# Nine weight slots in turn for the experts, the norms and the output projection by token half, and the first expert's gate product ahead of its up product

**Trace summary.** The page is one execution under the profiler, slowest core; times in us unless marked ns, Lnnn a source line. Parts: engine busy times, 40 slices in busy tenths (PEclk is TensorE's granted clock), DMA queues, the critical chain, the costliest instruction groups (busy, mean ns, idle before and its releaser), DMA issues.

```text
span 885.6 us, 11117 instructions
## 1 busy us (share of the span) xinstructions
PE 802.8 (91%) x4464; PEld 466.3 (53%) x4464; DVE 273.4 (31%) x779; ACT 172.0 (19%) x408; POOL 56.2 (6%) x49
## 2 busy tenths in 40 slices
PE   6999999899999999996569999999899999998662
PEld 5887478746444443443238768555644344434331
DVE  2465955615321111211114134332621111111104
ACT  2443131402110100110012125541210011101002
POOL 1020120201100000000004000000200000000001
PEclk9999999999999999998889999999999999999777
DMA  9954223376497999999999620118999699999991
GB/s 311 385 197 175 96 96 126 136 289 249 149 387 280 335 364 395 392 396 392 393 396 361 238 95 24 73 48 321 403 342 379 249 356 390 395 395 392 397 390 52
DMA packets 108990, 248.85 MB, mean 281 GB/s; under 512 B 4936, under 2 KB 7568, under 8 KB 108944
## 3 DMA queue, kind: packets, MB, share of 16 engines
q1 hardware_dynamic: 103808, 241.18, 73.6%
q0 software_dynamic: 1456, 5.26, 1.7%
q10 hardware_dynamic: 3680, 1.77, 0.8%
HBM read 247.13 MB, written 1.06 MB: 280 GB/s over the span
## 4 chain that ended last, share of the span: by engine, by line
PE 72%; DMA 10%; DVE 7%; SPq 6%; issue 2%; ACT 1%; POOL 1%; ACTq 0%; POOLq 0%; PEldq 0%; DVEq 0%
PE bank L889 17%; PE bank L574 16%; DMA ring<-in_moe_w_up 8%; PE bank L921 7%; SPq L463 6%; PE bank L871 5%; PE bank L931 4%; PE bank L1161 3%; PE bank L825 3%; DMA ring<-in_moe_w_down 2%; PE bank L1149 2%; PE bank L583 2%; PE bank L947 1%; PE bank L548 1%; PE bank L554 1%
## 5 line engine op out<-in xcount | busy, mean ns | idle before, releaser
L1207 ACT ACTIVATE arena<-bank 128x512 f32<-128x512 f32 (+6 forms) x154 | 71.7, 471 | 528.1 <-PE bank L889 164.1
L889 PE MATMUL bank<-ring,arena 128*64 128x512 f32 x704 | 155.1, 594 | 2.3 <-DMA ring<-in_moe_w_up 2.3
L574 PE MATMUL bank<-xT,ring 128*128 128x256 f32 x640 | 142.7, 381 | 0.4 <-ACT xT L1207 0.3
L574 PEld LDWEIGHTS bank<-xT,ring 128*128 128x128 f32 x640 | 120.2, 190 | 18.2 <-issue 2.4
L889 PEld LDWEIGHTS bank<-ring,arena 128*64 128x64 f32 x704 | 50.3, 137 | 99.7 <-issue 98.2
L947 PE MATMUL bank<-ring,arena 128*32 128x256 f32 x512 | 43.3, 512 | 36.5 <-DMA ring<-in_moe_w_up 32.1
L921 PE MATMUL bank<-ring,arena 128*64 128x512 f32 x320 | 72.7, 596 | 0.0
L1944 DVE COPY arena<-bank 64x512 f32<-64x512 f32 x24 | 16.7, 694 | 134.3 <-PE bank L921 134.3
L871 PEld LDWEIGHTS bank<-arena,xN 128*128 128x128 f32 x448 | 53.0, 192 | 6.6 <-issue 4.8
L2161 POOL TENSOR_TENSOR xN<-xN,arena 128x512 f32<-128x512 f32 x14 | 19.9, 1432 | 575.4 <-DVE xN L1766 575.4
L871 PE MATMUL bank<-arena,xN 128*128 128x128 f32 x448 | 54.4, 275 | 1.4 <-ACT arena L1207 1.4
(11 more groups left out here) (231 smaller groups left out, 757.6 us busy)
## 6 DMA issues: line engine op xcount, KB each, us to landing
ring<-in_moe_w_gate SPq DMA_DIRECT2D x30, 2048.0 KB, 14.3
ring<-in_moe_w_up SPq DMA_DIRECT2D x30, 2048.0 KB, 16.1
ring<-in_moe_w_down SPq DMA_DIRECT2D x28, 2048.0 KB, 17.8
ring<-in_a_w_in SPq DMA_DIRECT2D x7, 2048.0 KB, 20.4
ring<-in_b_w_kv SPq DMA_DIRECT2D x4, 2048.0 KB, 21.4
ring<-in_a_w_out SPq DMA_DIRECT2D x2, 2048.0 KB, 8.0
arena<-in_moe_w_gate SPq DMA_DIRECT2D x2, 2048.0 KB, 8.6
arena<-in_moe_w_up SPq DMA_DIRECT2D x2, 2048.0 KB, 14.8
```

The costliest lines, as they stand in the source:

```text
L574: last = pe.matmul(ps(name, i)[:, 0:T], slot(n)[:, kc, ct * P:(ct + 1) * P], xT[:, kc, :], start=kc == 0, stop=kc == KC - 1)
L889: last = pe.matmul(GU[par][64 * half:64 * half + 64, :], xeT[:, kc, par * CAP:(par + 1) * CAP], w[:, :, kc, 256 * half:256 * half + 256], ...
L1207: return act.activation(out_, in_, f, **kw)
```

**Starting point.**

| | us |
|---|---|
| median of 3 runs | 893.57 (889.86 to 894.18) |
| profiled execution, its own time | 887.88 |
| its span in the trace | 885.6 |
| TensorE matmul busy | 802.8 (91%) |
| VectorE busy | 273.4 (31%) |
| ScalarE busy | 172.0 (19%) |
| moved by DMA | 248.85 MB, mean 281 GB/s |

**Computes.**

```python
def grouped_moe(x, router_w, router_b, w_gate, w_up, w_down):
...
    for e in range(N_EXPERTS):
        h = jax.nn.silu(x @ w_gate[e]) * (x @ w_up[e])
        y = y + gate[..., e:e + 1] * (h @ w_down[e])
    return y

def reference(...):
...
    for l in range(DEPTH):
        if l < N_A_LAYERS:
            h = gated_deltanet_mixer(x, a_w_in[l], a_conv[l], a_A_log[l], a_dt_bias[l], a_norm_w[l], a_w_out[l])
        else:
...
            h = diff_attention_mixer(x, k_sh, v_sh, dist_bias, b_w_q[j], b_lambda[j], b_subln_w[j], b_w_out[j], lambda_init_for(l))
        x = layer_norm(DN_ALPHA * x + h, ln_w[l, 0], ln_b[l, 0])
        y = grouped_moe(x, router_w, router_b, moe_w_gate[l], moe_w_up[l], moe_w_down[l])
        x = layer_norm(DN_ALPHA * x + y, ln_w[l, 1], ln_b[l, 1])
    return x
```

**Modification.** The ring and the three arena slots become one pool of nine slots in the arena. A table that is worked out when the program is built (`home`) gives each load its slot: from expert 3 on, the next load takes the slot whose content is used up first, that of expert 2 included. The load that follows the first expert's gate matrix waits for the gate product alone, which is now made ahead of the up product as 16 products of 256 columns each. TensorE's loop over the middle pairs is written out. In layer 0 the heads are normed, turned and projected for token half 0 first, then for half 1. After both mixers the layer norm, the transposes and the logits go by token half too. The squares for the heads' norm are summed by ScalarE as it makes them, and the parts of the heads' norm are shared out anew among VectorE and GpSimd.

```diff
...
-        ring = sb("ring", [P, RING, SLOT])
...
-        arena = sb("arena", [P, 19456])
+        arena = sb("arena", [P, 7168 + POOL * SLOT])
...
-        ovw = view(7168, 3, SLOT)
+        pool9 = view(7168, POOL, SLOT)
+        ovw = pool9[:, 0:3, :]
...
+        home, held, times = {}, [None] * POOL, [0] * POOL
+        previous = {}
+        def settle(key, s):
+            times[s] += 1
+            home[key], previous[key], held[s] = (s, 16 * times[s]), held[s], key
+        def settle_experts(layer, gate0, gate1, down0, down1):
+            fixed = {0: gate0, 1: gate1, OWN: (1, 2)}
+            for e in (0, 1, OWN):
+                for part, s in zip("gu", sorted(fixed[e])):
+                    settle((layer, part, e), s)
+            for e, s in ((0, down0), (1, down1), (OWN, 0)):
+                settle((layer, "d", e), s)
+            used = []
+            for e in range(0, NE, 2):
+                used += [(layer, "g", 0), (layer, "u", 0)] if e == 0 else []
+                used += [(layer, "g", e + 1), (layer, "u", e + 1), (layer, "d", e)]
+                used += [(layer, "g", e + 2), (layer, "u", e + 2)] if e + 2 < NE else []
+                used += [(layer, "d", e + 1)] if e + 1 != SPARE else []
+            later = iter(used)
+            for e in range(FIXED - 1, NE):
+                pair = sorted(home[next(later)][0] for _ in range(2))
+                for part, s in zip("gu", pair):
+                    settle((layer, part, e), s)
+                if e > FIXED:
+                    settle((layer, "d", e - 1), home[next(later)][0])
+            settle((layer, "d", NE - 1), home[next(later)][0])
+            return used
+        for n in range(10):
+            settle(n, 3 + n % RING)
+        used = settle_experts(0, (home[4][0], home[5][0]), (home[6][0], home[7][0]), home[8][0], home[9][0])
+        left = sorted(range(3, POOL), key=lambda s: used.index(held[s]))
+        for j in range(8):
+            settle(BASE_B + j, left[j % RING])
+        at_b = [home[BASE_B + j][0] for j in range(8)]
+        settle_experts(1, (at_b[2], at_b[3]), (at_b[4], at_b[5]), at_b[6], at_b[7])
+        def after_load(eng, key):
+            s, count = home[key]
+            eng.wait_ge(slot_loaded[s], count)
+        def slot(key, k=KC):
+            return pool9[:, home[key][0], :].rearrange("p (k n) -> p k n", k=k)
+        def gate_and_up(layer, e):
+            a, b = home[layer, "g", e][0], home[layer, "u", e][0]
+            return pool9[:, a:b + 1:b - a, :].rearrange("p s (k n) -> p s k n", k=KC)
...
+            def wait_free(key):
+                last = previous[key]
+                if last is None:
+                    return
+                if not isinstance(last, int):
+                    layer, part, e = last
+                    if part == "g" and e == 0:
+                        sp.wait_ge(moe_sems[layer]["first_gate"], 1)
+                    else:
+                        sp.wait_ge(moe_sems[layer]["down_done" if part == "d" else "gu_done"], e + 1)
...
+                both(0)
                 if layer == 0:
-                    first_use(1, 0, 1)
+                    both(1)
                     for i in range(2):
                         wait_emptied(sp, "o1", i)
                 else:
                     wait_full(sp, "av", 2 * HB - 1)
-                own_expert(0, 1, ld_own_gu)
-                own_expert(1, 2, ld_own_gu)
+                both(OWN)
                 for i in range(4):
                     wait_full(sp, "oTb" if layer else "oTa", i)
                 spare_down(0, oN[:, :, :])
                 if layer == 1:
-                    first_use(1, 0, 1)
-                first_use(0, 2)
-                first_use(1, 2)
+                    both(1)
+                expert_load(layer, "d", 0)
+                expert_load(layer, "d", 1)
                 if layer == 0:
                     for i in range(4):
                         wait_full(sp, "ya", i)
-                    sp.wait_ge(Sm["first_normed"], 2)
-                    sp.wait_ge(Sm["o_normed"], 2)
-                own_expert(2, 0, ld_own_down)
+                    sp.wait_ge(Sm["first_normed"], 1)
+                    sp.wait_ge(Sm["o_normed"], 3)
+                expert_load(layer, "d", OWN)
                 wait_full(sp, f"lg{layer}")
                 spare_down(1, xTh)
-                first_use(3, 0, 1)
+                both(SPARE)
...
+                both(FIXED)
+                for e in range(FIXED + 1, NE):
+                    both(e)
+                    expert_load(layer, "d", e - 1)
+                expert_load(layer, "d", NE - 1)
...
-            def project_out(base, src, oname):
...
-            project_out(BASE_A + 8, oT, "a")
+            def turn_heads_a(tt):
+                for i in (2 * tt, 2 * tt + 1):
+                    if i == 0:
+                        pe.wait_ge(Sm["first_normed"], 1)
+                    else:
+                        pe.wait_ge(Sm["o_normed"], i)
+                    transposes("oTa", i, [oN[:, tt, kc * P:(kc + 1) * P] for kc in range(4 * (i % 2), 4 * (i % 2) + 4)])
+            def out_a(i):
+                tt, n = i // 2, i % 2
+                after_load(pe, 8 + n)
+                for kc in range(KC):
+                    if kc % 4 == 0:
+                        wait_emptied(pe, "oTa", 2 * tt + kc // 4)
+                    last = pe.matmul(ps("ya", i)[:, :], oT[:, kc, tt * P:(tt + 1) * P], slot(8 + n)[:, kc, :],
+                                     start=False, stop=kc == KC - 1)
+                last.then_inc(full[where["ya", i][0]], 1)
+            def logits(layer, tt):
...
+            turn_heads_a(0)
+            residual("ya", (0, 1))
+            out_a(0)
+            turn_heads_a(1)
+            out_a(1)
+            residual("ya", (2, 3))
+            out_a(2)
+            turn_x(1, 0)
+            out_a(3)
+            logits(0, 0)
+            before_fill(pe, "xT1", 3)
+            stay_warm(2, 7)
+            turn_x(1, 1)
+            logits(0, 1)
...
+                    if e == 0:
+                        for part in range(2):
+                            for kc in range(KC):
+                                for half in range(2):
+                                    last = pe.matmul(GU[0][64 * half:64 * half + 64, 256 * part:256 * part + 256], xeT[:, kc, 0:CAP],
+                                                     w[:, part, kc, 256 * half:256 * half + 256], start=kc == 0, stop=kc == KC - 1)
+                            last.then_inc(s["gu_done" if part else "first_gate"], 1)
+                        return
...
                 two_experts(0, first=True)
-                two_experts(1)
-                with pe.Fori(2, GROUPS - 2) as pair:
+                for pair in range(1, GROUPS - 2):
...
+            for i in range(3):
                 half_out(i, 1)
+            turn_x(3, 0)
+            half_out(3, 1)
+            logits(1, 0)
+            before_fill(pe, "xT3", 3)
+            stay_warm(2, 7)
+            turn_x(3, 1)
+            logits(1, 1)
...
             squares(0)
+            roots(0)
             for i in range(2):
                 new_v1(i)
-            roots(0)
+            take_heads_a(0)
             squares(1)
             roots(1)
-            for i in (0, 2):
-                wait_full(act, "oTa", i)
-                emptied(go(oT[:, 2 * i:2 * i + 2, :], ps("oTa", i).rearrange("p (a b) -> p a b", a=2), ACT.Copy), "oTa", i)
-            layer_norm(0, "ya")
+            take_heads_a(2)
+            for tt in range(TT):
+                norm_left(0, "ya", tt)
+                xT_left(1, tt)
...
+                if r in (0, 2):
+                    for tt in range(TT):
+                        stats(tt, 0)
+                        stats(tt, 1)
+                        scales(tt)
+                        normalise(tt)
+                        xT_right(r + 1, tt)
+                        if tt == 0:
+                            dve.wait_ge(ld_lnp, 32 * (r + 1))
+                            wait_full(dve, f"xT{r + 1}", 0)
+                            for n in range(2):
+                                weigh(y, 0, n)
+                    wait_full(dve, f"xT{r + 1}", 2)
+                    return
...
```

More of the change, by code:

```diff
@@ L371, in build @@
         ld_first = sem("ld_first")
-        ld_own_gu, ld_own_down, ld_spare = sem("ld_own_gu"), sem("ld_own_down"), sem("ld_spare")
-        ring_loaded = [sem(f"ring{s}_loaded") for s in range(RING)]
+        ld_spare = sem("ld_spare")
+        slot_loaded = [sem(f"slot{s}_loaded") for s in range(POOL)]
         dve_step, act_step, pool_step = sem("dve_step"), sem("act_step"), sem("pool_step")
@@ L422, in _ @@
         def _(sp):
[L423 to L436, removed]
-                else:
-                    n -= BASE_B
-                    last = (("q", 3), ("k", 3), ("v", 1), ("q2", 3), ("k2", 3), ("v2", 1), ("yb", 2), ("yb", 3))[n]
-                    wait_full(sp, *last)
+            def wait_free(key):
```

(146 more changed lines are left out.)

208 lines of the change are left out of this document (78 added, 130 removed).

**Estimate beforehand.** The prediction took the kernel to be bound, where the change acts, by expert weight transfers. Its terms, 24 + 3.5 + 6 = 33.5 us off 893.6, gave 860 us, range 849 to 874.

**Outcome.** Faster: a run takes 2.9% less time than it did.

| | before | after |
|---|---|---|
| median | 891.72 us (4 runs, 889.21 to 894.18) | 865.95 us (4 runs, 864.16 to 868.09) |
| profiled execution, its own time | 887.88 us | 865.80 us |
| its span | 885.6 us | 863.8 us |
| TensorE matmul busy | 802.8 us | 797.2 us |
| moved by DMA, mean | 248.85 MB, 281 GB/s | 248.91 MB, 288 GB/s |

The ratio after/before is 0.971 (95% interval 0.967 to 0.975), 25.8 us less between the medians. The bytes are the same and TensorE's work nearly so; the bytes go earlier.

The account below looks back on a forecast made before the run.

Parts of the forecast that it names:

- 24 us for transfers that no longer run dry in the expert stages: Expert stages, both layers: nine slots in turn remove the dry stretches, about 12 us per layer, 24 us for both.
- 3.5 us for the first expert's gate slot: First expert, layer 0 only: its gate product alone frees its slot half a product earlier, 3.5 us.
- 6 us for the token halves: Layer 0, output projection to first expert's product (49.8 us) and the wait ahead: shrink by 6 us; little in layer 1.
- The main cause: Expert stages: TensorE waits at the end for weights not moved in earlier dry stretches; nine slots in turn mend this, 24 us.
- my count of slot releases finds no dry stretch left: Expert stages with nine slots: slot releases counted against 5.3 us a load leave no stretch where transfers run dry.
- That layer 1 would gain nothing: First expert's early gate slot in layer 1: not counted, since the queue should still be busy with loads ahead of the experts.
- The way to a slower end: Small instructions from split halves and unrolled TensorE loop stall, transfers as slow in sum: near 900 us; slower by over 0.5%, chance 0.04.

**Why the prediction was right, and where its sum went wrong.**

The prediction was 860 us, from three terms: 24 us for transfers that no longer run dry in the expert stages, 3.5 us for the first expert's gate slot, 6 us for the token halves. Measured were 865.95 us, 25.8 us less than before instead of 33.5.

**The main cause is as predicted: nine slots in turn keep the expert weights coming, and the end of each expert stage is set by them.** Before, the transfers fell to 241 GB/s in 280 to 300 us of the span and to 248 in 680 to 700, for want of a free slot; after, both stretches show 392. The expert stage of layer 0 became 11.2 us shorter, and from the end of attention to the last scatter of layer 1 9.9 us. With all else of the change kept (and the issue order of expert 5 mended), going back from nine slots to six cost 24.7 us (860.1 to 884.8), and the slow stretches came back with 259 and 225 GB/s. The SyncE queue then issued the up matrix of the last expert of layer 0 193.1 us after the first expert's product began, instead of 178.5.

**The step that failed is "my count of slot releases finds no dry stretch left".** The count seems to have taken for granted that whichever slot comes free is loaded at once. But the SyncE queue issues in program order and waits at each load, and the change sorts the two slots of a pair by number. For expert 5 that puts the matrix whose slot is released at 258 us ahead of the one whose slot is free at about 251. Nothing is issued from 243.1 to 258.2 us, transfers worth 4.6 us are lost; in layer 1 it happens again (329 GB/s in 640 to 660 us against 386 with the order mended, (386 - 329)/386 x 20 = 3.0 us). Issuing the other one first took the dry stretch away and brought the last up matrix of layer 0 out 4.8 us earlier. The time was 860.1 us, 5.9 us less than the change's 865.95 and 3.1 less than the 863.2 of the changed kernel run again; by the stages of the traces it is 3.5 us. These are sizes near the spread between runs, and the two kernels were not run side by side. So the term of 24 us came out at about 21 in the traces (11.2 + 9.9).

**That the kernel with this order mended takes the 860 us that were predicted is in part luck.** Beside its own runs of the kernel before (892.97 us) it takes 32.9 us less, against 33.5 predicted. 24.7 of them go with the three slots; with six slots the early gate slot shows nothing (the last up matrix of layer 0 at 193.1 us, at 192.8 before), so its share is most likely in the 24.7 too, against 24 + 3.5 = 27.5 counted. The other 8.2 would then be the halves and what goes with them, against 6. The two errors go opposite ways.

**The early gate slot, counted as 3.5 us, did not show in the change.** The dry stretch that follows is ended by expert 2's product, whatever time the transfers began: with the products made together again, the stage was 218.5 us against 218.7, and the last up matrix was issued 183.2 us after the first expert's product against 183.3. With the order mended the split brings that matrix out 3.2 us earlier; it is worth 2.3 us in the stage and 5.1 us by the medians, nearly all of it in layer 0. That layer 1 would gain nothing, since its queue is still busy then, was right: 257.3 us without the split, 257.1 with it, and the transfers ran at 407 GB/s in the 14 us around the start of its experts' products.

**The token halves, counted as 6 us, are worth that or a little more, but not in the profiled execution.** The way from the delta rule's first `o` product to the first expert's product was 71.9 us before, 65.4 us in a second profile of the change, 73.1 us with the halves undone. In the first profile of the change it was 68.7 us, since TensorE's clock was at half over the ranks and the gather (2.4 of the 3.3 us lie in these pieces); and the stages ahead of it, which the change hardly touches, took 1.9 us longer than in the profile before. That is why the experts start only 1.3 us earlier there. By the medians undoing the halves cost 9.5 us, and the two profiled executions differ by 7.4. The estimate of 6 us was not added up from rows and had no term for the clock.

"TensorE: Matmul & The Clock Gate" of the Trainium skill, section "What's actually happening", says that the gate has two levels and is set by how busy the engine has been of late. This case's traces agree on the two levels: the same two products of the last residual took 0.95 us at the one and 1.89 us at the other. What sets the level was not tried here.

**The way to a slower end, that the small instructions and the written-out loop stall TensorE, did not come.** The changed kernel has 4504 matmul records against 4464 and is busy 797.2 us against 802.8; a pair of experts takes 28.86 us with the loop and 28.87 us without it (309.99 to 338.85 us of the span before, 308.72 to 337.59 after, from the gate and up product of expert 6 to that of expert 8).

**What to carry to other kernels.**

Where a stage ends on transfers, look for the stretches earlier in it where the rate falls below the saturated one: what was not moved there was paid at the end here, and the deeper pool of slots bought it back only until the next dry stretch. When slots of different release times share one issuing queue, issue in the order in which they come free; a single pair the wrong way round cost 4.6 us of transfers in layer 0 and about 3 us in layer 1. And count an early release only if nothing behind it waits for something that does not move: the half product freed its slot 3.5 us sooner, and a later wait took all of it back.

**What the runs showed of the hardware.**

Nearly the same code reached the delta rule's first `o` product at 157.4 to 163.9 us in eight profiles of this case, without regard to the change: 157.4 before, 157.6 with the products together in the change's order, 159.1 to 163.9 in the others. In those six the first 64 product records took 15.7 to 16.9 us instead of 14.05, and in the four at 162.7 us or later the granted clock stood at 0.89 in 30 to 60 us of the span, against 1.00. Here are the first records of the changed kernel run again, in its chain of waits, then its window from 30 to 60 us, and last the window of the kernel before:

```profile
12.63 16.91 PE bank L588 x64
```

```profile
30.00:60.00 30.00, 30.00 (x154) 25.37 (x153) 14.29 (x36) 9.59 (x19) 0.00 (x0) 0.89 0.87 317
```

```profile
30.00:60.00 30.00, 29.66 (x164) 25.22 (x164) 17.24 (x49) 13.57 (x27) 3.17 (x3) 1.00 0.86 318
```

So single profiles of one kernel differ by several us ahead of the stages where this change acts: the changed kernel reached the point at 159.3 us and then at 163.9. The parts of the span had to be measured from a common piece, not from the start. What decides at which level the clock begins in a run was not tried.
